# Two neighbouring gate and up parts of an expert in one transfer, from the 19th expert on

### What does this kernel compute?

```python
def moe(xn, w_router, b_router, w_gate_up, b_gate_up, w_down, b_down):
    ...
    for e in range(N_EXPERTS):                       # 32
        a = xt @ w_gate_up[e] + b_gate_up[e]         # 1024 x 2048 weights, 8 MB
        gate = jnp.minimum(a[:, :D_FF], SWIGLU_LIMIT)
        up = jnp.clip(a[:, D_FF:], -SWIGLU_LIMIT, SWIGLU_LIMIT)
        h = (up + 1.0) * gate * jax.nn.sigmoid(SWIGLU_ALPHA * gate)
        out = out + combine[:, e:e + 1] * (h @ w_down[e] + b_down[e])   # 1024 x 1024, 4 MB
    return out.reshape(B, S, D)
```

### What was edited?

From expert 18 on (the 19th), two neighbouring gate and up parts of an expert come in one transfer of 4 MB: parts 1 and 2 of an even expert, into slots 1 and 2, and parts 0 and 1 of an odd one, into slots 4 and 5. SyncE waits for both slots and issues one transfer, whose completion adds 16 to the semaphore of the first slot alone. PE's wait for the first of the two parts now stands for both. Where it waits for the second, the count asked for is that of this slot's earlier single loads (9, and those of the trunk), which was reached long before, so that wait passes; the last down part that goes to slot 2 is counted accordingly. The loops of PE are split at q = 9 so that both forms of the wait exist. The other parts, the down parts and the work of all other engines are as before. The instruction streams show the difference only in the number of SyncE's issues (from `128x4096` twice to `128x8192` once) and in the split loop of PE.

```diff
+DOUBLE = (1, 0)
+FIRST_DOUBLED = NE // 4 + 1
...
-            def gate_up_of(e, j):
+            def gate_up_of(e, j, chunks=1):
...
-                return w_gate_up[0, bass.ds(e, 1)].rearrange("o (p c) n -> p (o c) n", p=P)[:, 2 * j:2 * j + 2, :]
+                return w_gate_up[0, bass.ds(e, 1)].rearrange("o (p c) n -> p (o c) n", p=P)[:, 2 * j:2 * j + 2 * chunks, :]
...
+            def load_gate_up_doubled(e, odd, used):
+                for j in range(4):
+                    n = GATE_UP_SLOT[j][odd]
+                    if j == DOUBLE[odd]:
+
+                        sp.wait_ge(S(f"slot{n}_used"), used)
+                        sp.wait_ge(S(f"slot{n + 1}_used"), used)
+                        sp.dma_start(ring[:, n * SLOT:(n + 2) * SLOT].rearrange("p (c n) -> p c n", n=2 * DFF), gate_up_of(e, j, 2))\
+                            .then_inc(S(f"slot{n}_loaded"), 16)
+                    elif j != DOUBLE[odd] + 1:
+                        load_expert(n, gate_up_of(e, j), used)
...
                 with sp.Fori(NE // 4, NE // 2 - 1) as q:
                     load_down(2 * q, p * N_DOWN + 2 * q)
-                    load_gate_up(2 * q + 2, 0, p * (NE // 2 + 1) + q + 1)
+                    load_gate_up_doubled(2 * q + 2, 0, p * (NE // 2 + 1) + q + 1)
                     load_down(2 * q + 1, p * N_DOWN + 2 * q + 1)
-                    load_gate_up(2 * q + 3, 1, p * (NE // 2) + q + 1)
+                    load_gate_up_doubled(2 * q + 3, 1, p * (NE // 2) + q + 1)
...
+            def second_loads(e, p, q, doubled):
+
+                return p * (FIRST_DOUBLED + 1 - e) + (FIRST_DOUBLED if doubled else q + 1)
+
-            def gate_up_rows(first, last, e, p, q):
+            def gate_up_rows(first, last, e, p, q, doubled=False):
...
-                    if k % 2 == 0:
+                    if k % 2 == 0 and k // 2 == DOUBLE[e] + 1:
+                        pe.wait_ge(S(f"slot{n}_loaded"), 16 * (second_loads(e, p, q, doubled) + trunk_loads(n)))
+                    elif k % 2 == 0:
                         pe.wait_ge(S(f"slot{n}_loaded"), 16 * (p * (NE // 2 + 1 - e) + q + 1 + trunk_loads(n)))
...
-                with pe.Fori(1, NE // 2 - 1) as q:
+                with pe.Fori(1, FIRST_DOUBLED) as q:
                     expert_pair(q, p, False)
-                expert_pair(NE // 2 - 1, p, False, True)
+                with pe.Fori(FIRST_DOUBLED, NE // 2 - 1) as q:
+                    expert_pair(q, p, False, doubled=True)
+                expert_pair(NE // 2 - 1, p, False, True, True)
```

More of the change, by code:

```diff
@@ L455, in load_expert @@
                 sp.dma_start(slot(n).rearrange("p (c n) -> p c n", n=rows.shape[-1]), rows).then_inc(S(f"slot{n}_loaded"), 16)
-            def gate_up_of(e, j):
+            def gate_up_of(e, j, chunks=1):
                 if isinstance(e, int):
-                    return w_gate_up[0, e].rearrange("(p c) n -> p c n", p=P)[:, 2 * j:2 * j + 2, :]
-                return w_gate_up[0, bass.ds(e, 1)].rearrange("o (p c) n -> p (o c) n", p=P)[:, 2 * j:2 * j + 2, :]
+                    return w_gate_up[0, e].rearrange("(p c) n -> p c n", p=P)[:, 2 * j:2 * j + 2 * chunks, :]
+                return w_gate_up[0, bass.ds(e, 1)].rearrange("o (p c) n -> p (o c) n", p=P)[:, 2 * j:2 * j + 2 * chunks, :]
             def down_of(e, h):
@@ L1197, in turn_hidden, with last_down_loads @@
                 mm.then_inc(S("hidden_turned"), 1)
+            def last_down_loads(j, p):
+                return (p + 1) * (FIRST_DOUBLED + 1 if j == GATE_UP_SLOT[DOUBLE[0] + 1][0] else NE // 2 + 1)
             def down_rows(n, p, e, at=None):
@@ L1206, in down_rows @@
                     if c == 0:
-                        pe.wait_ge(S(f"slot{j}_loaded"), 16 * (p * N_DOWN + e + 1 if at is None else (p + 1) * (NE // 2 + 1) + trunk_loads(j)))
+                        pe.wait_ge(S(f"slot{j}_loaded"), 16 * (p * N_DOWN + e + 1 if at is None else last_down_loads(j, p) + trunk_loads(j)))
                     for half in range(2):
@@ L1227, in banks_clipped, with expert_pair @@
                 pe.wait_ge(S("up_clipped"), n)
-            def expert_pair(q, p, first, last=False):
+            def expert_pair(q, p, first, last=False, doubled=False):
                 m = p * (NE // 2) + q
@@ L1237, in expert_pair @@
                 pe.wait_ge(S("x_pair"), 2 * m + 2)
-                gate_up_rows(0, 4, 0, p, q)
+                gate_up_rows(0, 4, 0, p, q, doubled)
                 if not first:
                     turn_hidden(n - 1)
-                gate_up_rows(4, KC, 0, p, q)
+                gate_up_rows(4, KC, 0, p, q, doubled)
                 if first and isinstance(m, int):
@@ L1248, in expert_pair @@
                 bias_rows(1)
-                gate_up_rows(0, 4, 1, p, q)
+                gate_up_rows(0, 4, 1, p, q, doubled)
                 turn_hidden(n)
@@ L1253, in expert_pair @@
                 scatter(m, 0, 5)
-                gate_up_rows(4, KC, 1, p, q)
+                gate_up_rows(4, KC, 1, p, q, doubled)
                 scatter(m, 5, KC)
```

### What does the profiler show before the change?

How to read it: one execution, slowest core, us unless ns; L and a number is a source line. 1 busy time by engine, 2 the same in 40 slices (tenths; PEclk the granted TensorE clock), 3 DMA queues, 4 the chain that set the end, 5 groups by cost and what they waited for, 6 DMA issues and landing times.

```text
span 1422.5 us, 17783 instructions
## 1 busy us (share of the span) xinstructions
PE 1343.6 (94%) x7308; PEld 718.1 (50%) x7308; DVE 353.2 (25%) x775; ACT 252.7 (18%) x541; POOL 83.9 (6%) x104
## 2 busy tenths in 40 slices
PE   7999999999999989999999889899999998998987
PEld 5757887588887734434434334344344243342422
DVE  2762442310234522212201112112122121220112
ACT  3423331511123401111101011011111010110102
POOL 1550212000101000000000000000000000000000
PEclk9999999999999999999999999999999999999999
DMA  9783465833737799999999999999999999999995
GB/s 329 241 313 113 154 207 146 312 119 119 281 133 296 303 379 391 425 428 428 429 428 429 429 428 428 428 428 428 420 428 429 428 430 428 428 428 428 428 428 237
DMA packets 62437, 494.75 MB, mean 348 GB/s; under 512 B 5247, under 2 KB 6472, under 8 KB 37816
## 3 DMA queue, kind: packets, MB, share of 16 engines
q1 hardware_dynamic: 50904, 453.95, 77.1%
q0 software_dynamic: 11488, 40.17, 8.4%
HBM read 487.05 MB, written 7.05 MB: 347 GB/s over the span
## 4 chain that ended last, share of the span: by engine, by line
PE 76%; DMA 20%; DVE 3%; issue 1%; SPq 0%; ACT 0%; POOL 0%; DVEq 0%
PE bank L1183 21%; PE bank L680 16%; PE bank L1210 13%; DMA ring<-in_w_gate_up 11%; DMA arena<-in_w_down 8%; PE bank L1169 4%; PE bank L1222 4%; PE bank L639 3%; PE bank L652 2%; PE bank L1190 1%; PE bank L704 1%; PE bank L790 1%; PE bank L1196 1%; PE bank L1119 1%; PE bank L1033 1%
## 5 line engine op out<-in xcount | busy, mean ns | idle before, releaser
L1183 PE MATMUL bank<-ring,arena 128*64 128x512 f32 x1536 | 345.9, 599 | 8.0 <-DMA ring<-in_w_gate_up 7.3
L1210 PE MATMUL bank<-arena 128*64 128x512 f32 x976 | 223.8, 609 | 30.7 <-DMA arena<-in_w_down 30.7
L1183 PEld LDWEIGHTS bank<-ring,arena 128*64 128x64 f32 x1536 | 105.2, 137 | 227.1 <-issue 209.1
L680 PE MATMUL bank<-arena,ring 128*128 128x264 f32 x896 | 204.9, 388 | 0.0
L680 PEld LDWEIGHTS bank<-arena,ring 128*128 128x128 f32 x896 | 168.2, 190 | 31.9 <-issue 3.9
L1210 PEld LDWEIGHTS bank<-arena 128*64 128x64 f32 x976 | 68.8, 140 | 171.7 <-issue 126.5
L2208 DVE TENSOR_TENSOR resid<-resid,bank 128x264 f32<-128x264 f32 x128 | 54.9, 429 | 375.0 <-PE bank L1222 373.5
L1183 PE MATMUL bank<-arena 128*64 128x512 f32 x512 | 115.5, 593 | 3.3 <-DMA arena<-in_w_gate_up 3.3
L2213 DVE TENSOR_SCALAR arena<-bank 128x512 f32<-128x512 f32 x32 | 22.0, 687 | 318.5 <-PE bank L1183 318.5
L1660 ACT COPY arena<-bank 64x512 f32<-64x512 f32 x63 | 36.5, 580 | 237.9 <-PE bank L1210 237.1
L1183 PEld LDWEIGHTS bank<-arena 128*64 128x64 f32 x512 | 36.6, 137 | 77.5 <-issue 67.4
(11 more groups left out here) (314 smaller groups left out, 975.0 us busy)
## 6 DMA issues: line engine op xcount, KB each, us to landing
ring<-in_w_gate_up SPq DMA_DIRECT2D x96, 2048.0 KB, 28.9
arena<-in_w_down SPq DMA_DIRECT2D x61, 2048.0 KB, 22.2
arena<-in_w_gate_up SPq DMA_DIRECT2D x32, 2048.0 KB, 28.8
ring<-in_w_in SPq DMA_DIRECT2D x10, 2048.0 KB, 10.9
ring<-in_w_down SPq DMA_DIRECT2D x3, 2048.0 KB, 44.6
out<-arena POOLq DMA_DIRECT2D x10, 512.0 KB, 5.3
arena<-in_state_gla POOLq DMA_DIRECT2D x8, 512.0 KB, 4.8
ring<-in_w_o_mla SPq DMA_DIRECT2D x2, 2048.0 KB, 8.5
```

The costliest lines, as they stand in the source:

```text
L680: mm = nc.tensor.matmul(lin_bank(name)[0:m, 0:width], w(ring_name, nk, cols)[:, k, a:a + m], rhs[:, k, 0:width], start=(k == 0), stop=(k = ...
L1183: mm = nc.tensor.matmul(B[i // 2][CAP * (i % 2):CAP * (i % 2) + CAP, :], xg[:, k, CAP * e:CAP * e + CAP], slot(n)[:, a:a + 512], start=Fal ...
L1210: mm = nc.tensor.matmul(B[4][CAP * half:CAP * half + CAP, :], hT[:, c, CAP * (k // 4):CAP * (k // 4) + CAP], slot(j)[:, a:a + 512], start= ...
```

### How long did it take before?

| | |
|---|---|
| median of 3 runs | 1426.2 us (1424.7 to 1426.3) |
| the profiled execution | 1424.4 us |
| its span in the trace | 1422.5 us |
| PE busy | 1343.6 us, 94% of the span |
| DVE / ACT / POOL busy | 25% / 18% / 6% |
| bytes moved by DMA | 494.75 MB, mean 348 GB/s |
| gate and up parts, down parts | 128 and 64, 2048 KB each |

### Did it help?

The edit hardly moved the run time (+0.36%).

| | before | changed |
|---|---|---|
| median of 6 runs | 1426.54 us (1424.7 to 1430.35) | 1432.74 us (1429.65 to 1434.16) |
| profiled execution | 1424.4 us | 1431.17 us |
| its span | 1422.5 us | 1429.4 us |
| end of PE's last wait for gate and up weights | 1374.93 us | 1375.81 us |
| from there to the end of the span, called the tail below | 47.6 us | 53.6 us |

The ratio is 1.0036 with a 95% interval of 1.0025 to 1.0047: slower, by 3.6 to 6.7 us; the two medians are 6.2 us apart. Foreseen were 1430.8 us, +4.6 on the before of then, in a range of 1427.2 to 1433.0.

A forecast was written before the change was run, and what follows sets the result against it. The weight stream was taken to set the pace, with PE alone bounding the tail. Later wait +3.5, slow clock +2.1 and cheaper stream -1.0 gave +4.6 us on 1426.2: 1430.8 us, range 1427.2 to 1433.0.

The forecast's parts named there:

- rival 2: Behind the last wait: a longer slow stretch of 2.9 us and no cheaper stream, +6.1 us, 1432.3 us; chance 0.10.
- the clock term: Behind PE's last wait: TensorE's clock falls to the slow rate for a stretch, +2.1 us, taken at 7 in 10.
- the loads of code: At the tenth pair: instructions for PE's second loop body might stall PE a few us, covered by slack; price nothing.
- What bounds the kernel: Second half: the stream of weights sets the pace, a part per 4.89 us; PE has 4.9 us to spare per pair.
- The later wait, +3.5 us: Odd experts: part 0 must wait for part 1; slack returns this mid-stream, but not behind the last wait, +3.5 us.
- the prediction's sentence that no load is waited for in the tail: From the landing of expert 31's second part to the span's end, 47.6 us: PE and short steps, no load waited for.
- Rival 1: At the last wait the clock stays up, because the pair before used part of the slack; +2.5 us, 1428.7; chance 0.25.
- The stream, -1.0 us: In the weight stream: 14 merged transfers need fewer packets, saving between 0.3 and 2.5 us, taken as -1.0 us.
- the line through the earlier trace rows: Two windows of DMA packets, 92.8 and 548.8 ns each, give 20 ns per packet that do not depend on size.
- The even part, 0.4 us: Even expert's part 1 waits for part 2: PE wants it at 1350.0, it lands at 1350.4; 0.4 us, inside the slack.

The follow-up runs named there:

- the kernel with the waits alone: Changed kernel's PE waits and split loop, but loads stay 2 MB each as before the change; 1432.62 us, ratio 1.0040 against the kernel before.

### Why was the prediction right, point by point?

*The number.* It fell in the range, but above the forecast's own span of 1428.9 to 1432.3 and at the time of rival 2. The profiled pair, with the shift taken off, grew by 5.8 us against the 4.6 of the sum: the clock term was 0.7 us too small, the loads of code, priced at nothing, cost 0.8, and 0.3 us of waiting in the tail before went away. That the misses stayed inside the range is in part luck.

*What bounds the kernel.* Right. The stream sets the pace; in mid-stream neither late waits nor slow stretches cost anything, and the experiment without expert 31's transfer shows that directly.

*The later wait, +3.5 us.* Right, and shown twice: with the clock's part taken off, the tails of the five kernels with the late wait are 50.7 to 50.8 us (53.6 - 2.8, 52.8 - 2.1, 53.2 - 2.4, 50.8 - 0, 53.0 - 2.2), against 47.3 in the three other kernels whose last wait is for part 1 of expert 31 alone. The 47.6 of before hold the 0.25 us for the down part besides, so the prediction's sentence that no load is waited for in the tail was not quite right.

*The clock, +2.1 us at 7 in 10.* Right in kind, too small in size, and helped by luck. In the changed kernel's profile it is 9.91 - 7.09 = 2.8 us; over the four profiled kernels where it falls at the last wait 2.8, 2.1, 2.4 and 2.2, mean 2.4. The bounds 1.69 to 2.86 hold there, but in the pair before it was 8.49 - 7.09 = 1.4. So a wait of 4.06 us remained behind that stretch, longer than the 2.5 to 3.7 foreseen, and the clock fell again. Rival 1, that the stretch before protects the last wait, did not happen at the last wait, but what it describes does exist. In the kernel with the waits alone PE took 9.87 us behind the wait of expert 27, only 2.81 us of waiting were left at expert 29, the clock stayed up there, and expert 31 had the full 5.11 us with a fall. Had that order stood one pair later, the clock term would have been nothing, and the 7 in 10 of the prediction came from no row that tells which pair it falls on.

The warning of the Trainium skill ("TensorE: Matmul & The Clock Gate", HAM oscillation), that the clock falls back each time round, agrees with the changed kernel from expert 23 on: five waits, five slow stretches, granted clock 0.71 to 0.83. In the kernel with the waits alone it did not hold each time round: behind the wait of 2.81 us the granted clock was 1.00.

*The stream, -1.0 us.* Right. Pairs that begin at 1200.06, 1258.64, 1317.22 and 1375.81 are 58.58 or 58.59 us apart, against 58.76 from 1257.23 to 1315.99 before, some 0.17 us for two merged transfers, which would be 1.2 us for 14. Measured as a whole, against the kernel with the split alone, it is 1.05 us: from the 963.37 row's counterpart to the last wait 411.30 us (964.51 to 1375.81) instead of 412.35 (964.15 to 1376.50). That is 0.08 us for the 9 packets that each DMA engine is spared, 9 ns each, under half of the 20 ns of the line through the earlier trace rows, which stays an upper bound.

The fit of the Trainium skill ("DMA: Bandwidth & Descriptors", Anatomy of one DMA), 2.0 us fixed for a transfer, is given there for transfers issued from GpSimd, and these come from SyncE. It is no price in this stream, which is never dry: a merged transfer saved 0.08 us.

*Code, priced at nothing.* Wrong by 0.8 us, as far as profiled executions tell. The prediction looked for a stall of PE and found cover for it; the cost is in the stream, which has none. With it, the profiled pair closes: the shift at the 963.37 row 1.1 (964.51 in the changed kernel), the stream -1.0, the split +0.8, the later wait +3.5, the clock +2.8 and the down part's wait -0.3, together 6.9, against 1429.4 - 1422.5 = 6.9 us.

*The even part, 0.4 us.* Priced for a PE that is already 3.5 us late, where it was right (no wait at 1349.08 and after). Alone it is a wait of 3.5 us; my expectation for the run with even experts only had missed that.

### What carries over to other kernels?

Where a stream of loads sets the pace and the engine follows close behind, as here, the size of the last transfers that are waited for decides, not that of the many in mid-stream: the work that could start with the first half moves behind the wait, and nothing gives it back. Merge transfers where there is slack ahead of the end, keep the last ones small, and ask of each longer wait of TensorE what its clock does afterwards. Count code as traffic when a loop is split: here two instruction packets moved on the DMA engines while the weights filled them, and the stream lost 0.8 us.

### What did the runs show of the hardware that was not expected?

- Whether the clock falls is not set by the length of the wait alone. With 12 matmuls ahead of it, a wait of 2.10 us was followed by 8.79 us for the 32 instructions, and waits of 2.17 and 2.18 us in the same kernel by 7.09. Without them, waits of 2.56, 2.70 and 2.81 us left the clock up, while waits of 2.77, 2.79 and 2.99 us were followed by a slow stretch, as was each wait for weights of 3.12 us and more in the ten traces. The rows are three of the kernel with the matmuls, and the one of the changed kernel with 2.79 us:

```profile
1199.45 8.79 PE L1209 MATMUL bank<-ring,arena 128*64 128x512 f32 x32 [2.10 <-DMA ring<-in_w_gate_up]
1258.04 7.09 PE L1209 MATMUL bank<-ring,arena 128*64 128x512 f32 x32 [0.89 <-DMA ring<-in_w_gate_up]
1316.61 7.09 PE L1209 MATMUL bank<-ring,arena 128*64 128x512 f32 x32 [2.17 <-DMA ring<-in_w_gate_up]
...
905.77 8.79 PE L1234 MATMUL bank<-arena 128*64 128x512 f32 x32 [2.79 <-DMA arena<-in_w_down]
```

- Two instruction packets in a full stream went with a loss of 0.8 us up to the last wait, measured as a difference of two profiled executions; a third kernel with the same split (the waits alone) is 3.4 us late at the last wait and 2.4 at the 963.37 row, 1.0 us.
